# Compression, query norms and query transposes moved into the projection phase; the mixers ordered by one table; the first products issued part by part

### Which function is being tuned?

```python
def retention(q, k, v, g):          # 4 heads of 64, chunks of 128
...
    scores = jnp.einsum('bhncd,bhnmd->bhncm', qc, kc) * intra_decay[:, None]
    intra = jnp.einsum('bhncm,bhnmd->bhncd', scores, vc)
...
    cross = jnp.einsum('bhncd,nbhde->bhnce', qc * q_decay, prev)
    o = (intra + cross).transpose(0, 2, 3, 1, 4).reshape(b, s, h, d)
    o = rms_norm(o).reshape(b, s, h * d)
    return (jax.nn.silu(g) * o).astype(q.dtype)
...
def nsa(q, k_c, v_c, k_s, v_s, k_w, v_w, gate_logits, q_gain, k_gain,
        pe_k, w1_k, w2_k, pe_v, w1_v, w2_v):
    qh = rms_norm(q.reshape(b, s, G, hpg, d), q_gain) * (d ** -0.5)
...
    def compress(t, pe, w1, w2):
        blocks = kv_heads(t)[:, win_idx] + pe[None, None, :, None, :]
        flat = blocks.transpose(0, 1, 3, 2, 4).reshape(b, n_cmp, G, CMP_LEN * d)
        return jax.nn.silu(flat @ w1) @ w2

    k_cmp = rms_norm(compress(k_c, pe_k, w1_k, w2_k), k_gain)
    v_cmp = compress(v_c, pe_v, w1_v, w2_v)
    p_cmp = masked_softmax(jnp.einsum('bghsd,bngd->bghsn', qh, k_cmp), cmp_mask)
    o_cmp = jnp.einsum('bghsn,bngd->bghsd', p_cmp.astype(v_cmp.dtype), v_cmp)
...
    imp = jnp.einsum('bghsn,nj->bgsj', p_cmp, overlap)
...
    _, sel_idx = lax.top_k(sel_score, n_sel)          # 8 blocks of 64 keys for each query
...
    # o_slc: softmax attention over the selected blocks; o_win: over the last 256 keys
    o = (gates[..., 0:1] * to_bshd(o_cmp) + gates[..., 1:2] * to_bshd(o_slc)
         + gates[..., 2:3] * to_bshd(o_win))
...
def reference(x, ...):
        h = rms_norm(x, norm_mix[l])
        z = jnp.einsum('bsd,de->bse', h, w_in[l])
        (r_q, r_k, r_v, r_g, c_b, c_c, c_h, n_q, n_kc, n_vc, n_ks, n_vs, n_kw, n_vw, n_g) = jnp.split(
            z, split_points, axis=-1)
...
        mixed = jnp.concatenate([y_ret, y_conv, y_nsa], axis=-1)
        x = x + jnp.einsum('bse,ed->bsd', mixed, w_out[l])
        h = rms_norm(x, norm_mlp[l])
        x = x + jnp.einsum('bsf,fd->bsd', jnp.square(jax.nn.relu(jnp.einsum('bsd,df->bsf', h, w_up[l]))), w_down[l])
```

### What does the change do?

- The store of the keys and values for the compression to HBM and its reload are gone: VectorE writes the scaled sums in their final layout in SBUF, in four operations a chunk where there were two.
- The compression, the query norms, the splitting and turning of the queries, the masks and the gates are computed in the projection phase, between the own fills. The gates are now produced transposed and turned by two transposes.
- At the start, TensorE issues 20 products of a cleared tile, and then the first products of chunk 0 half by half and part by part (high x high, high x low, low x high), each when its own operand is there.
- The list of the mixers is one table of letters (C compressed and selection, M maxima, S scores, V values, W window, P retention, K convolution). The ranking is a step of its own, and the convolution is split into four steps.
- The retention transposes and products work on pairs of heads: 4 transposes and 2 where there were 4 and 4, and 2 + 4 + 2 products where there were 12 for the output and the state; the last state update is left out.

```diff
--- before.py
+++ after.py
...
-            def store_kv(n):
-                sp.wait_ge(kv_read, n + 1)
-                sp.dma_start(kv_scratch[CHUNK_ORDER[n]], kv_out[:, n % 2, :, :]).then_inc(kv_stored[n % 2], 16)
...
-                if n >= 2:
-                    dve.wait_ge(kv_stored[n % 2], 16 * (n // 2))
-                for j in range(2):
-                    take = nc.vector.tensor_tensor(
-                        kv_out[:, n % 2, j, :].rearrange("p (l w) -> p l w", l=STRIDE),
-                        kv_ps[:, j * CHUNK:(j + 1) * CHUNK].rearrange("p (w l) -> p l w", l=STRIDE),
-                        rstd_bc[:, c:c + CHUNK].rearrange("p (w l) -> p l w", l=STRIDE), ALU.mult)
+                for g in range(GROUPS):
+                    rows = slice(g * HEAD, (g + 1) * HEAD)
+                    sums = kv_ps[rows, :].rearrange("p (j w l) -> p j l w", j=KINDS, l=STRIDE)
+                    scale = rstd_bc[rows, c:c + CHUNK].rearrange("p (w l) -> p l w", l=STRIDE)
+                    for half in range(2):
+                        ls = slice(half * PAIRS, (half + 1) * PAIRS)
+                        take = nc.vector.tensor_tensor(
+                            kvT[half * HEAD:(half + 1) * HEAD, :, g * NC + CHUNK_ORDER[n], :]
+                            .rearrange("p j (l w) -> p j l w", l=PAIRS), sums[:, :, ls, :],
+                            scale[:, ls, :].unsqueeze(1).to_broadcast([HEAD, KINDS, PAIRS, STRIDE]), ALU.mult)
                 take.then_inc(kv_read, 1)
...
+            def half_pass(bank, width, left, right, half, first=False, last=False):
+
+                for k in range(half * HK, (half + 1) * HK):
+                    for j in range(BANK // width):
+                        mm = nc.tensor.matmul(bank[:, j * width:(j + 1) * width], left(k, j), right(k, j),
+                                              start=first and k == half * HK and j == 0,
+                                              stop=last and k == (half + 1) * HK - 1, skip_group_check=True)
+                return mm
+
+            def first_kv():
+
+                hi, lo = w_slot(0)
+                w_cols = [lambda k, j, t=t: t[:, k, j * P:(j + 1) * P] for t in (hi, lo)]
+                tokens = [lambda k, j, t=t: t[:, k, 0:CHUNK] for t in (x_hi, x_lo)]
+                pe.wait_ge(x_hi_done, 1)
+                pe.wait_ge(w_hi_done, 1)
+                half_pass(kv_ps, CHUNK, w_cols[0], tokens[0], 0, first=True)
+                pe.wait_ge(x_lo_done, 1)
+                half_pass(kv_ps, CHUNK, w_cols[0], tokens[1], 0)
+                pe.wait_ge(w_lo_dve, 1)
+                half_pass(kv_ps, CHUNK, w_cols[1], tokens[0], 0)
+                pe.wait_ge(x_hi_done, 2)
+                pe.wait_ge(w_hi_done, 2)
+                half_pass(kv_ps, CHUNK, w_cols[0], tokens[0], 1)
+                pe.wait_ge(x_lo_done, 2)
+                half_pass(kv_ps, CHUNK, w_cols[0], tokens[1], 1)
+                pe.wait_ge(w_lo_pool, 1)
+                half_pass(kv_ps, CHUNK, w_cols[1], tokens[0], 1, last=True).then_inc(kv_sum, 1)
+
+            def first_keys():
+
+                hi, lo = w_slot(1)
+                rows = [lambda k, j, t=t: t[:, k, j * P:(j + 1) * P] for t in (x_hi, x_lo)]
+                w = [lambda k, j, t=t: t[:, k, :] for t in (hi, lo)]
+                for half in range(2):
+                    pe.wait_ge(w_hi_done, 3 + half)
+                    half_pass(ks_ps[0], WB, rows[0], w[0], half, first=half == 0)
+                    half_pass(ks_ps[0], WB, rows[1], w[0], half)
+                pe.wait_ge(w_lo_dve, 2)
+                half_pass(ks_ps[0], WB, rows[0], w[1], 0)
+                pe.wait_ge(w_lo_pool, 2)
+                half_pass(ks_ps[0], WB, rows[0], w[1], 1, last=True).then_inc(ks_sum, 1)
+
+            def first_ret():
...
+            pe.wait_ge(cleared, 1)
+            still = kept.state[:, :, :].rearrange("p q c -> p (q c)")
+            for _ in range(WARMING):
+                nc.tensor.matmul(turn_ps[:, 0:2 * P], still[:, 0:P], still, start=True, stop=True)
+            first_kv()
+            first_keys()
+            first_ret()
+            spread(0)
+            ret(1)
+            for n in range(1, NC):
                 kv(n)
                 keys(n)
                 spread(n)
-                if n >= 1:
-                    turn(n - 1)
-                    add_state(2 * n - 2)
-                    add_state(2 * n - 1)
+                turn(n - 1)
+                add_state(2 * n - 2)
+                add_state(2 * n - 1)
                 ret(2 * n)
                 ret(2 * n + 1)
             for f in range(len(FILLS)):
@@ -858,6 +1097,44 @@
                 own(f)
                 if f == 1:
                     turn(OWN_STEP)
...
+                    pe.wait_ge(cmp_in, 16 * 2)
+                    pe.wait_ge(kv_read, NC)
+                    for j in range(KINDS):
+                        if j == 1:
+                            pe.wait_ge(state_held, 1)
+                        for l in range(PAIRS):
+                            mm = nc.tensor.matmul(first_ps[j], w1[:, j, l, :],
+                                                  kvT[:, j, :, l * STRIDE:(l + 1) * STRIDE],
+                                                  start=l == 0, stop=l == PAIRS - 1)
+                        mm.then_inc(first_sum, 1)
+                if f == 3:
+                    pe.wait_ge(silu_done, 1)
+                    pe.wait_ge(w2_in, 16)
+                    for g in range(GROUPS):
+                        mm = nc.tensor.matmul(second_ps[:, g * P:(g + 1) * P], cmp_act[:, g, :], w2,
+                                              start=True, stop=True)
+                    mm.then_inc(second_sum, 1)
+                if f == HEAD_FREE - 1:
+                    pe.wait_ge(q_packed, 1)
+                    pe.wait_ge(k_copied, NC + 2)
+                    pe.wait_ge(packed_read, 1)
+                    pe.wait_ge(gates_exp, 1)
+                    for n in range(OWN_TILES * GROUPS):
+                        for h in range(HPG):
+                            mm = nc.tensor.transpose(queries_ps[n][:, h * P:(h + 1) * P],
+                                                     kept.q_pack[:, n * HPG + h, :], ident[:, :])
+                        mm.then_inc(q_turned, 1)
+                if f == 8:
+                    pe.wait_ge(own_read["dve"], 3)
+                    for t in range(OWN_TILES):
+                        mm = nc.tensor.transpose(gates_ps[:, t * NGATES:(t + 1) * NGATES],
+                                                 gates_T[:, t * P:(t + 1) * P], ident[0:NGATES, 0:NGATES])
+                    mm.then_inc(gates_turned, 1)
+                if f == 5:
+                    pe.wait_ge(kc_packed, 1)
+                    for g in range(GROUPS):
+                        mm = nc.tensor.transpose(packed_ps[:, g * P:(g + 1) * P], kc_pack[:, g, :], ident[:, :])
+                    mm.then_inc(kc_turned, 1)
...
-QUERIES = ("squares", "sums", "normalise", "high", "low", "fill", "read")
-
-PIECES = ("exps", "fill qq", "read qq", "gates", "fill kz", "read kz", "fill scores", "read scores", "fill output",
+PIECES = ("fill qq", "read qq", "fill kz", "read kz", "fill scores", "read scores", "fill output",
           "read output", "output sums")
 
-COMPRESSION = ("first 0", "first 1", "later half", "bias", "exp", "silu", "second", "block rows", "squares", "normalise", "pack", "keys")
...
+CONVOLUTION = ("products", "taps 0", "taps 1", "gated")
+PR = 5
+
+
+ORDER = ("WWWCWCWCPPCCWWPCPWWCPCPMMCCMPWPMWPWMMPWCWPWWCWPPWMPWPMMWMMWMWMMWMWMPMWCWSCSWWWVSVCSCWSWVCMSMCVVS"
+         "MSMVMCMSWSMCSVWMVMSMSCVWMVVWCVMWMVWMSCMSMWWCVVMMMVCWMSSVCWMWVVSMVMCSVSWVVMMSCMSWSVCSMWVMVSSWMVSS"
+         "VWVCSPMWCMVSMCMVVVWWMMVWWSVMSWVMMWSSWWVMMSSVSMMVVMVSKMVMVSMMSKVVSVSSMVSMMSVSVMVKVSSVVSSVVVVSSVSV"
+         "KPSSVSVSVVVSVSVSSVSVVVVVVV")
 
...
-        queries = [("queries", 0, piece) for piece in QUERIES]
-        prep = self.prep(0)
-        self.steps = queries[:5] + self.compression(0, 2) + queries[5:6] + self.compression(2, 5) + queries[6:]
-        self.steps += prep[:5]
-        window, following = self.window(0), self.window(1)
-        window = window[:HPG] + following[:HPG] + window[HPG:]
-        self.steps += merge(merge(prep[5:], self.compression(5, len(COMPRESSION))) + self.prep(1), window)
-        self.steps += merge(self.compressed(0) + self.select(0), following[HPG:])
-        maxima = self.selected_maxima(0)
-        early = self.window(2)[:2]
-        first = self.compressed(1)
-        self.steps += merge(first[:-1], maxima[:-1]) + early + maxima[-1:] + first[-1:]
-        for u in range(units):
-            i, g = divmod(u, GROUPS)
-            keys = self.key_tiles(u, SLC)
-            own = [("scores", u, SLC, keys[0])]
-            for before, j in zip(keys, keys[1:]):
-                own += [("scores", u, SLC, j), ("values", u, SLC, before)]
```

(128 more changed lines are left out.)

727 lines of the change are left out of this document (298 added, 429 removed).

### What did one profiled run look like?

One profiled execution on the slowest core, in us unless ns is written; L12 is line 12 of the kernel. 1 busy time (PEld: TensorE's weight loads), 2 busy tenths in 40 slices (PEclk: granted clock), 3 DMA queues, 4 the chain that ended last, 5 costly groups with the idle time before them and its releaser, 6 DMA issues. The chain is left out here.

```text
span 704.1 us, 9331 instructions; the slowest of 8 cores (692.1 to 704.1 us)
## 1 busy us (share of the span) xinstructions
PE 651.8 (93%) x3752; PEld 534.0 (76%) x3752; DVE 325.0 (46%) x546; ACT 257.6 (37%) x400; POOL 209.9 (30%) x184
## 2 busy tenths in 40 slices
PE   1899999999999998698889999996989999999997
PEld 1788998899889997565545455443889999898996
DVE  3462544353326552533663736632657343424323
ACT  4642344133223632522123434335445433334330
POOL 1662255135422525621000000000225344342522
PEclk9899999999999998668579999999899999999999
DMA  8834341433134692700000000001546646555311
GB/s 207 252 128 143 113 125 48 143 113 108 51 88 155 178 213 60 240 0 0 1 0 1 0 1 0 1 0 61 189 170 239 215 168 215 179 180 183 116 60 61
DMA packets 27019, 77.59 MB, mean 110 GB/s; under 512 B 3520, under 2 KB 10560, under 8 KB 24896
## 3 DMA queue, kind: packets, MB, share of 16 engines
q1 hardware_dynamic: 26976, 77.00, 34.4%
HBM read 73.84 MB, written 3.15 MB: 109 GB/s over the span
## 5 line engine op out<-in xcount | busy, mean ns | idle before, releaser
L1945 POOL TENSOR_TENSOR out_down_lo<-lasting_down_raw,out_down_hi 128x2048 fp32r<-128x2048 f32 x17 | 79.1, 4650 | 286.1 <-ACT out_down_hi L1995 286.1
L2121 PE MATMUL out_up<-out_x2T_hi,out_up_hi 128*128 128x256 f32 x256 | 72.4, 283 | 1.9 <-DVE out_x2T_lo L2064 1.9
L2121 PE MATMUL out_up<-out_x2T_hi,out_up_lo 128*128 128x256 f32 x256 | 72.4, 283 | 0.0
L2121 PE MATMUL out_up<-out_x2T_lo,out_up_hi 128*128 128x256 f32 x256 | 72.4, 283 | 0.0
L1419 ACT ACTIVATE mix_probs<-mix_score 128x512 f32<-128x512 f32 x74 | 43.9, 598 | 75.8 <-PE mix_score L1795 56.1
L1828 PE MATMUL mix_selected<-mix_probs,kept_v_s 128*66 128x512 f32 x124 | 65.4, 610 | 0.0
L1567 DVE TENSOR_REDUCE mix_part_max<-mix_maxima 128x1 f32<-128x512 f32 (+1 forms) x64 | 42.7, 673 | 38.1 <-PE mix_maxima L1751 27.2
L1995 ACT CAST out_down_hi<-lasting_down_raw 128x2048 fp32r<-128x2048 f32 x20 | 38.1, 1907 | 46.2 <-PE out_acc L2103 43.6
L730 PE MATMUL proj_ret<-kept_w_tail_hi,proj_xT_hi 128*128 128x512 f32 x128 | 52.0, 406 | 2.0 <-POOL kept_w_tail_lo L372 2.0
L730 PE MATMUL proj_ks<-proj_w_head_hi,proj_xT_hi 128*128 128x256 f32 x192 | 53.7, 280 | 0.0
L730 PE MATMUL proj_ks<-proj_w_head_lo,proj_xT_hi 128*128 128x256 f32 x192 | 53.6, 279 | 0.0
(11 more groups left out here) (348 smaller groups left out, 1599.1 us busy)
## 6 DMA issues: line engine op xcount, KB each, us to landing
lasting_up_raw<-in_w_up_blocks SPq DMA_DIRECT2D x16, 1024.0 KB, 5.8
lasting_down_raw<-in_w_down SPq DMA_DIRECT2D x16, 1024.0 KB, 4.9
proj_x_raw<-in_x_chunks SPq DMA_DIRECT2D x16, 512.0 KB, 7.1
proj_x_nat<-in_x_rows SPq DMA_DIRECT2D x16, 512.0 KB, 4.3
proj_w_raw<-in_w_blocks SPq DMA_DIRECT2D x14, 512.0 KB, 6.0
lasting_down_raw<-in_w_out SPq DMA_DIRECT2D x4, 1024.0 KB, 6.3
proj_w_late<-in_w_blocks SPq DMA_DIRECT2D x6, 512.0 KB, 4.4
kept_w_early<-in_w_blocks SPq DMA_DIRECT2D x4, 512.0 KB, 14.5
```

What stands on the lines that cost most here:

```text
L1945: return sub(dn_lo[:, d % 2, :, :], dn_raw[:, d % 2, :, :], dn_hi[:, d % 2, :, :].bitcast(F32), ALU.subtract)
L2121: mm = nc.tensor.matmul(up_ps[n % 2][:, j * T:(j + 1) * T], w[:, n % 2, k, cols], h[:, k, :], start=k == 0 and i == 0, stop=k == KT - 1 an ...
```

### What were the times without the change?

| | |
|---|---|
| time, median of 3 runs | 723.73 us |
| all three runs | 702.34, 723.73, 734.51 us |
| span of the profiled execution (slowest core, core 7) | 704.1 us |
| spans of the eight cores | 692.1 to 704.1 us |
| mean granted TensorE clock of the cores | 0.944 to 0.958 |
| PE (matmul) busy | 651.8 us, 93% |
| DVE (VectorE) busy | 325.0 us, 46% |
| ACT (ScalarE) busy | 257.6 us, 37% |
| POOL (GpSimd) busy | 209.9 us, 30% |

### Did it help?

Change in run time: -5.5%.

| | before | after |
|---|---|---|
| time, median (lowest to highest of 5 runs) | 723.73 us (702.34 to 762.39) | 666.05 us (661.79 to 681.95) |
| span of the profiled execution, slowest core | 704.1 us | 664.2 us |
| spans of the eight cores | 692.1 to 704.1 us | 655.2 to 664.2 us |
| mean granted clock of the cores | 0.944 to 0.958 | 0.979 to 0.990 |
| PE busy | 651.8 us, 93% | 636.0 us, 96% |

The ratio is 0.945 (95% interval 0.939 to 0.951): about 39 us less.

The account below looks back on a forecast made before the run. TensorE, busy 93% of the span, was taken to bound the kernel. Terms 28 + 2 + 4 - 3 = 31 us less took 702 to 704 us to about 672 us; the prediction was 674 us, range 652 to 700 us.

Parts of the forecast that it names:

- The sum: Whole kernel: 28 + 2 + 4 - 3 = 31 us less, from 702 to 704 us to about 672 us.
- The head of the mixers, 28 us of 43 us: Mixers' head, 264 to 370 us: at most 43 us idle and slow-clock time, of which 28 us comes back.
- two thirds: Mixers' head: the share of the 43 us of idle and slow-clock time expected back, 28 us.
- a late selection other work: Mixers: one order table puts window work of all units in front, so a late selection finds other work; no separate size.
- The products that move were to cost the same in the projection: Projection, between its own fills: moved products cost the same work there, with TensorE dense at clock 1.00.
- The retention in pairs and the dropped state update were to save 2 us: Retention in the mixers: products in pairs of heads and the dropped last state update save another 2 us.
- The start was to give back 4 us: Kernel start: part-by-part issue with cleared products in front gives back about 4 us, bounded by the tokens' second half.
- New waits at the end of the projection were to cost 3 us: Projection's end: packed queries and gates must be ready before the transposes, one chain reads all banks; costs 3 us.
- The strongest way to the other side: Projection: delayed weight splitting starves own fills, clock falls, table still stalls; about 705 or 730 us; over 2% slower 0.03.

### Why the time came out near the prediction, and which steps of it did not hold

**The main cause.** TensorE's short stops in the mixers, and the low clock behind them, are what the change takes away, and it takes both of its halves to do so: the move of the compression, query norms and turned queries into the projection, and the order table. (Times of stages are means of the eight cores; "slow" is the length of a stage times one minus its granted clock.) Idle time of the mixers fell from 24.6 us to 10.8 us and slow time from 23.6 us to 3.6 us, together 33.8 us, beside the 38 us by which the eight spans got shorter in the mean (the two overlap a little, as idle time at the low clock is in both).

The old kernel and the new one differ by 33.9 us in the projection behind the start and the mixers together (456.6 us against 422.7 us). With the move, but the mixers in their old order, the difference was 2.0 us (454.6 us). With the order table, but the chains left at the head of the mixers, it was 13.4 us (443.2 us). Together they bring 18.5 us more than the sum of the two. One projection code took between 256.8 and 260.6 us in three executions, so the 2.0 us are within what executions differ by. In the mixers alone, which vary less (163.7 us, and 163.5 us in the run without the cleared products), the table is worth 11.9 us without the move (210.5 to 198.6 us) and 30.3 us with it (194.0 to 163.7 us).

The waits show how the two need each other. The move gives the table operands that are ready from its first letter on, and the table gives TensorE other work while a compressed score, a ranking or a selection is under way. With the table but without the move, TensorE waits at its head for 3.9, 4.0 and 2.5 us, with a granted clock of 0.56 over 25 us. With the move but in the old order, it waits for 5.1 us at the head and for 2.2 and 1.7 us at the first compressed weights and the first selection, with a clock of 0.61 over 35 us. With the eight window steps put ahead of that first wait of 5.1 us, the old order still needed 189.1 us for the mixers.

**What was gained.** That stops and clock belong together was shown by filling four waits of the old kernel with transposes that nobody reads: the clock from 282 to 312 us rose from 0.83 to 1.00, and the kernel got quicker (ratio 0.991, 0.985 to 0.997). The Trainium skill, "TensorE: Matmul & The Clock Gate", section "What's actually happening", says that a monitor sets the engine's clock, half or full, by how busy the engine has been of late. By that rule the filled gaps had to raise the clock, and the trace agrees.

**The predicted time.** 674 us was forecast in a range of 652 to 700 us, 666.05 us was measured. The sum was 31 us less; the ratio says 39 us, and the mean span of the eight cores 38 us. The 7 us between 31 and 38 us are mostly two terms: the mixers gave 5.8 us more than forecast, and the new waits of the projection cost 2 us less.

**The head of the mixers, 28 us of 43 us.** The forecast took idle and slow time of the windows from 264 to 370 us on core 7 and let two thirds of it come back. In the first 100 us of the mixers 28.5 us came back (38.9 to 10.4 us), so this size was met. It was read on the core with the most slow time (30.9 us in its mixers, 23.6 us in the mean), and two thirds was a choice, so part of the closeness is luck. The sum put nothing for the mixers behind the head, where another 5.3 us came back (9.3 to 4.0 us). The forecast named both halves of the change, the chains taken out and the table that gives a late selection other work, but it gave neither a price, and did not say that one is worth little without the other. The windows before showed that the head was not only the moved work: the lowest clock, 0.53, stood at 335 to 352 us, behind a wait of 2.6 us for the first selection, where no query norm and no compression was left to wait for.

**The products that move were to cost the same in the projection.** Held. Without idle and slow time the rest of the projection grew by 11.8 us and the mixers shrank by 13.0 us.

**The retention in pairs and the dropped state update were to save 2 us.** The two figures above leave 1.2 us for it and for all other work that changed. No run undid the pairs alone, so its own share stays open.

**The start was to give back 4 us, by issue part by part and by cleared products.** The stretch to the first key product measured 4.0 us less. The cleared products had little part in it: without them it took 19.5 us in place of 18.8 to 19.3 us. They raise the clock of the first products (8 of them take 1.29 us in place of 2.05 us), but the stage waits for the second half of the tokens.

They can also stand in the way. On core 0 the tokens landed at 7.84 us, the first weights were split at 11.78 us, and the first real product started at 11.95 us. On core 2, where the first weights were split at 9.76 us, it started only at 12.59 us, behind the cleared ones; without these it started within 0.2 us of the split weights on every core. Kernel after, core 2:

```profile
7.81 5.13 PE L1078 MATMUL proj_turn<-kept_state 128*128 128x256 f32 x23
12.59 1.30 PE L964 MATMUL proj_kv<-proj_xT_hi,kept_w_head_hi 128*128 128x256 f32 x8
```

**New waits at the end of the projection were to cost 3 us.** The size was near, the place was wrong: idle time of the rest of the projection rose by 2.2 us on the mean core, its slow time fell by 1.1 us. The longest wait of the kernel after is not at its end but in its second chunk. Waits of TensorE up to the mixers, core 0, after, and the waits of VectorE and ScalarE that led to the first of them:

```profile
PE proj_turn L1044 <- DVE proj_k_pack L726: 3.8, 1, 3.8
PE proj_kv L912 <- DVE proj_xT_lo L701: 2.0, 1, 2.0
PE proj_turn L1078 <- POOL kept_state L489: 1.1, 1, 1.1
PE proj_kv L964 <- ACT kept_w_head_hi L536: 0.8, 1, 0.8
PE proj_kv L964 <- POOL kept_w_head_lo L448: 0.3, 1, 0.3
```

```profile
44.16 1.06 ACT L560 ACTIVATE proj_x_nat<-proj_x_nat 128x1024 f32<-128x1024 f32 x1 [4.05 <-DMA proj_x_nat<-in_x_rows]
47.86 0.96 DVE L715 TENSOR_TENSOR proj_k_normed<-proj_k_raw,proj_k_rstd 128x256 f32<-128x256 f32 x1 [5.58 <-POOL proj_k_rstd L461]
55.99 0.65 PE L1044 MATMUL proj_turn<-lasting_ident,proj_k_pack 128*128 128x128 f32 x4 [3.84 <-DVE proj_k_pack L726]
```

The packed keys are late, but not because VectorE is full: it stood idle for 5.6 us for GpSimd's scale of the keys, which came late as ScalarE had waited 4.1 us for a transfer of token rows. TensorE, which started earlier, now reaches the transposes before the keys; in the kernel before this wait does not occur on any core. At the end of the projection, where the queries and gates are turned, TensorE does not wait. At the start, the first product of the kernel before waited for 12.2 us and its second half for 2.4 us; after, the waits behind the first real product are 0.8 us and 0.3 us.

**The strongest way to the other side**, splitting engines delayed and the own fills starved, did not show: VectorE is busy for 135.9 us of the 262.2 us of the rest of the projection (109.7 us of 245.4 us before, core 0), and the clock there is 0.99 in both.

### What carries over to other kernels?

Where a phase loses time to short stops of an in-order TensorE, ask for each stop separately what work could stand in front of it and whether that work's own operands are there. Moving a chain of latency away and reordering what is left can be worth little each and much together (2.0 and 13.4 us against 33.9 us here), so a trial of one alone is no verdict on it. Read the granted clock window by window beside the idle time and ask which stop stands before each low; useless products in a gap show in one run whether the clock follows it.

### What was not expected of the hardware?

- Transposes of the identity that nobody reads made the kernel quicker by some 6 us (ratio 0.991, 0.985 to 0.997); the granted clock over 30 us rose from 0.83 to 1.00.
- None of the stops behind which the clock fell was long: with the table alone the longest were 3.9, 4.0 and 2.5 us, ending at 286, 290 and 304 us, and the mean clock from 284 to 309 us was 0.56. In the kernel after, windows with stops of 1.7 and 1.8 us still read 0.91.
- Not every low of the kernel before stood behind a wait of the mixers. From 264 to 268 us TensorE was busy throughout with the last products of the projection, those of the gates, and the clock fell to 0.50 while they still ran; the mixers began at 270.8 us. Core 7:

```profile
264.00:268.00 4.00, 4.00 (x37) 4.00 (x37) 0.10 (x1) 0.00 (x0) 0.00 (x0) 0.97 0.13 27
268.00:272.00 4.00, 3.05 (x12) 2.75 (x13) 0.31 (x1) 1.85 (x6) 1.36 (x2) 0.50 0.12 15
```

- Without the cleared products the first products run slower, but the windows view does not show it and reads 1.00 for this stretch; it shows in the products, 8 of which took 2.05 us at 9.6 us and 1.11 us at 17.4 us.
